# A routed-expert stage: indirect stores of expert outputs, a router in four column groups, and one matrix load behind the first gathers

## The diff under test

- The outputs of sets 0 to 10 are stored by GpSimd with indirect transfers, one for a set; slots without a token get a row number out of bounds and are skipped. The zero fill of the output area in DRAM, early in the kernel, covers all rows (22 x 128, before 11 x 128).
- The router's products go in four column groups of TensorE (k modulo 4), with weights padded to 32 columns. The four partial sums are added by a product with a 0/1 matrix, which also transposes them.
- The squares of the last tile's norm are taken in two halves, straight from the mixer's output sums. Context transposes and products are placed anew among the router's steps.
- The selection matrices' product (last_T) moves from the middle of the first quad to the place before the first gate product.
- The load of the seventh matrix (i == 6) waits also for the four gathers of set 0.

```diff
@@ moe_steps
-        if q == 0:
-            todo.append(("last_T", 0))
@@ loads (SyncE)
             elif i == 6:
                 filled(sp, "sc", turn["sc", "cv"])
+                for j in range(4):
+                    sp.wait_ge(x_first[j], 16)
@@ TensorE
+        def router_product(k, lo, hi):
+            group = slice(32 * (k % 4), 32 * (k % 4 + 1))
+            return mm(buf("mm", n_r)[group, lo:hi], w_rt[:, k, :], xT2[:, k, lo:hi], start=(k < 4), stop=(k >= 4))
...
-        router_three(0, 6)
+        for k in range(KD):
+            drained(pe, "tp", turn["tp", "xT2", k])
+            router_product(k, 0, LAST)
+        cx_transposes(2)
+        cx_transposes(3)
+        cv_products(0, 2)
         pe.wait_ge(xs2_ready, TT)
         for b in range(2):
             ...
-        router_three(6, KD)
+        cv_products(2, 3)
         for k in range(KD):
             drained(pe, "tp", turn["tp", "xT2_last", k // 4])
-            last = mm(buf("mm", n_r)[0:20, LAST:SEQ], w_rt[:, k, :], xT2[:, k, LAST:SEQ], start=(k == 0), stop=(k == KD - 1))
+            last = router_product(k, LAST, SEQ)
...
-            last = transpose(buf("mm", n)[:, t * 20:(t + 1) * 20], logit_T[:, t * P:(t + 1) * P], ident[0:20, 0:20])
+            last = mm(buf("mm", n)[:, t * 20:(t + 1) * 20], logit_T[:, t * P:(t + 1) * P], four_sum[:], start=True, stop=True)
         fill(last, "mm", n)
         gate_row(1)
-        cx_transposes(2)
-        cx_transposes(3)
-        cv_products(0, 3)
+        cv_products(3, 8)
...
-        cv_products(7, CT * KD)
+        cv_products(12, CT * KD)
+        n = turn["mm", "last_T"]
+        ...
+            last = mm(buf("mm", n)[:, t * P:(t + 1) * P], slot_pick[:, c * TT + t, :], ident[:],
+                      start=(c == 0), stop=(c == 1))
@@ ScalarE
-        norm2_squares(TT - 1)
+        t = TT - 1
+        for c in range(2):
+            drained(act, "mm", turn["mm", "w_out", 2 * t + c])
+            ins = S.activation(xs2[:, t, c * CH:(c + 1) * CH], x[:, t, c * CH:(c + 1) * CH], ACT.Square,
+                               accum_out=ssq[:, 0:1] if c == 0 else ssq[:, 4 + t:5 + t])
+        ...
+        cx_copies(2)
+        cx_copies(3)
@@ ScalarE, y_copy
-            drained(act, "sc", n)
-            act.dma_start(y_d[s * P:(s + 1) * P, :], y_sb[:, s % 2, :]).then_inc(y_stored[s % 2], 16)
@@ VectorE
+        drain(V.tensor_scalar(empty, buf("mm", n)[:, 0:SUB_SETS].rearrange("p (s j) -> p j s", j=4), -1.0,
+                              float(2 * ROWS), ALU.is_ge, ALU.mult), "mm", n)
+        drained(dve, "mm", n)
+        for j in range(4):
+            rows = slice(SUB * j, SUB * (j + 1))
+            V.tensor_tensor(y_row[rows, :], empty[rows, j, :], tok_f[rows, :], ALU.add).then_inc(y_row_ready, 1)
+        ...
+        last_picks()
@@ GpSimd
-        pool.dma_start(y_d[(SETS - 1) * P:ROWS, :].rearrange("(p s) n -> p s n", p=P),
-                       ring[:, 2, 0:D].unsqueeze(1).to_broadcast([P, SPILL + 1, D])).then_inc(y_zeroed, 16)
+        pool.dma_start(y_d.rearrange("(p s) n -> p s n", p=P),
+                       ring[:, 2, 0:D].unsqueeze(1).to_broadcast([P, SETS + SPILL, D])).then_inc(y_zeroed, 16)
...
+        def store_set(s):
+            drained(pool, "sc", turn["sc", "down", s])
+            pool.indirect_dma_start(out=y_d, out_offset=bass.IndirectOffsetOnAxis(ap=y_row[:, s:s + 1], axis=0),
+                                    in_=y_sb[:, s % 2, :], in_offset=None, bounds_check=ROWS - 1, oob_is_err=False
+                                    ).then_inc(y_stored[s % 2], 16)
+
+        pool.wait_ge(xq_stored, TT * 16)
+        for s in range(PASSES + 2):
+            gather_set(s)
+        pool.wait_ge(y_row_ready, 4)
+        pool.wait_ge(y_zeroed, 16)
+        for name, s in moe_steps():
+            if name == "x" and PASSES <= s < SETS - 2:
+                gather_set(s + 2)
+            elif name == "down" and s < SETS - 1:
+                store_set(s)
```

More of the change, by code:

```diff
@@ L302, in build @@
     lam = sb("lam", [P, 4])
-    w_rt = sb("w_rt", [P, KD, 20])
+    w_rt = sb("w_rt", [P, KD, 32])
+    four_sum = sb("four_sum", [P, 20])
     b_rt = sb("b_rt", [P, 20])
@@ L324, in build @@
     r_m = sb("r_m", [P, 6, TT])
-    picks = sb("picks", [P, 2, TT, EXPERTS])
+    picks = w_rt[:, 0:4, :].rearrange("p (c t) (h e) -> p c (t h) e", c=2, e=EXPERTS)
     sel_pad = sb("sel_pad", [P, 2 * TT + 1, EXPERTS])
@@ L339, in build @@
     place_f = sb("place_f", [P, 2, TT])
-    tok_f = sb("tok_f", [P, TT])
+    tok_f = sb("tok_f", [P, SETS])
     tok_below = sb("tok_below", [P, TT])
@@ L357, in build @@
     sel = sel_pad[:, TT:2 * TT, :]
-    logit_T = pT[0:20, 0, :]
+    logit_T = pT[:, 0, :]
     last_pick = o_sb[:, 0:512]
@@ L362, in build @@
     idx = o_sb[:, 512:512 + SUB_SETS + 1].bitcast(I32)
+    y_row = o_sb[:, 576:576 + SETS].bitcast(I32)
+    empty = r_a[:].rearrange("p t e -> p (t e)")[:, 0:SUB_SETS].rearrange("p (s j) -> p j s", j=4)
     place = s_buf[:, 0, 0, 384:384 + (TT + 1) * EXPERTS].rearrange("p (t e) -> p t e", e=EXPERTS)
@@ L493, in build @@
     book("sc", "cv")
+    for m in (2, 3):
+        book("tp", "cxT", m)
     for b in range(2):
         book("tp", "xT2_last", b)
-    for m in (2, 3):
-        book("tp", "cxT", m)
     book("mm", "router_T")
@@ L503, in build @@
     book("mm", "ids")
+    book("mm", "last_T")
     for name, m in moe_steps():
@@ L508, in build @@
             book("sc", "down", m)
-        elif name == "last_T":
-            book("mm", "last_T")
     for t in range(TT):
@@ L619, in build @@
     ms_ready = sem("ms_ready")
+    last_ssq_half = sem("last_ssq_half")
     rstd_ready = sem("rstd_ready")
@@ L637, in build @@
     y_zeroed = sem("y_zeroed")
+    idx_ready, y_row_ready = sem("idx_ready"), sem("y_row_ready")
     ids_zeroed, ids_stored = sem("ids_zeroed"), sem("ids_stored")
@@ L1144, in cv_products @@
                 fill(last, "sc", n)
-        pe.wait_ge(w_rt_ready, 1)
+        pe.wait_ge(w_rt_ready, 3)
         n_r = turn["mm", "router_T"]
         claim(pe, "mm", n_r)
[L1149 to L1153, removed]
+        def router_product(k, lo, hi):
+            group = slice(32 * (k % 4), 32 * (k % 4 + 1))
+            return mm(buf("mm", n_r)[group, lo:hi], w_rt[:, k, :], xT2[:, k, lo:hi], start=(k < 4), stop=(k >= 4))
         def gate_row(c):
@@ L1191, in _ @@
         fill(last, "mm", n)
-        cv_products(3, 7)
+        cv_products(8, 12)
         n = turn["mm", "ids"]
@@ L1200, in _ @@
         fill(last, "mm", n)
-        cv_products(7, CT * KD)
+        cv_products(12, CT * KD)
+        n = turn["mm", "last_T"]
+        claim(pe, "mm", n)
+        for i in range(2 * TT):
+            c, t = i % 2, i // 2
+            pe.wait_ge(last_ready, i + 1)
+            last = mm(buf("mm", n)[:, t * P:(t + 1) * P], slot_pick[:, c * TT + t, :], ident[:],
+                      start=(c == 0), stop=(c == 1))
+        fill(last, "mm", n)
         def gate_or_up(m, s):
@@ L1242, in _ @@
                 down(s)
[L1243 to L1251, removed]
         spills = spill_count(pe)
@@ L1660, in _ @@
                     drain(S.copy(xT2[:, 2 * m, 0:LAST], buf("tp", n)[:, 0:LAST]), "tp", n)
-        norm2_squares(TT - 1)
+        t = TT - 1
[3 more added lines that the diff above has]
+                               accum_out=ssq[:, 0:1] if c == 0 else ssq[:, 4 + t:5 + t])
+            if c == 0:
+                ins.then_inc(last_ssq_half, 1)
+            else:
+                ins.then_inc(ssq_ready, 1)
+        cx_copies(2)
+        cx_copies(3)
         n = turn["tp", "xT2_last", 0]
@@ L1667, in _ @@
         filled(act, "mm", n)
-        drain(S.copy(logit_T, buf("mm", n)[0:20, :]), "mm", n)
+        drain(S.copy(logit_T, buf("mm", n)), "mm", n)
         def gate_row_copy(c):
@@ L1680, in _ @@
         gate_row_copy(1)
-        cx_copies(2)
-        cx_copies(3)
         n = turn["sc", "cv"]
@@ L1685, in _ @@
         drain(S.copy(cv_kept, buf("sc", n)), "sc", n)
+        n = turn["mm", "last_T"]
+        filled(act, "mm", n)
+        drain(S.copy(last_pick, buf("mm", n)), "mm", n)
         def y_copy(s):
@@ L1711, in _ @@
                 y_copy(s)
[L1712 to L1715, removed]
         spills = spill_count(act)
@@ L2101, in _ @@
         link(V.tensor_scalar(quarter[:], quarter[:], 4.0 * NO_ROW, None, ALU.add))
-        V.tensor_tensor(w_rt[:], w_rt[:], gain2[:].unsqueeze(2).to_broadcast([P, KD, 20]), ALU.mult).then_inc(w_rt_ready, 1)
+        V.memset(w_rt[:, :, 20:32], 0.0).then_inc(w_rt_ready, 1)
+        V.tensor_reduce(four_sum[:], ident[:].rearrange("p (g c) -> p c g", g=4)[:, 0:20, :], AX.X, ALU.add).then_inc(w_rt_ready, 1)
+        V.tensor_tensor(w_rt[:, :, 0:20], w_rt[:, :, 0:20], gain2[:].unsqueeze(2).to_broadcast([P, KD, 20]),
+                        ALU.mult).then_inc(w_rt_ready, 1)
         dve.wait_ge(lam_exp, 1)
@@ L2164, in _ @@
                     c = int(name[-1])
+                    if (m, c) == (TT - 1, 1):
```

(30 more changed lines are left out.)

## The program it belongs to

```python
x = x + y                                     # first mixer
x = x + hier_moe(rmsnorm(x, norm_ffn[i]), ...)

def hier_moe(x, w_group, b_group, w_router, b_router, w_gate, w_up, w_down):
    logit_g = (xt @ w_group + b_group)        # 4 groups
    g_sel = jnp.argmax(logit_g, -1)
    logit_e = (xt @ w_router + b_router)      # 4 experts in each group
    # the two best experts of the chosen group, with weights
    ...
    y = jnp.zeros_like(xt)
    for g in range(N_GROUPS):
        e = slice(g * EXPERTS_PER_GROUP, (g + 1) * EXPERTS_PER_GROUP)
        h = jax.nn.silu(jnp.einsum('nd,edf->nef', xt, w_gate[e])) * jnp.einsum('nd,edf->nef', xt, w_up[e])
        h = h * combine[:, g, :, None].astype(h.dtype)
        y = y + jnp.einsum('nef,efd->nd', h, w_down[e])
    return y.reshape(B, T, D)
```

## Where the time went without the edit

| | |
|---|---|
| median of 3 runs | 891.64 us (891.13 to 892.61) |
| profiled execution, own time | 891.35 us |
| its span in the trace | 889.6 us |
| PE busy | 876.1 us (98%) |
| DVE, ACT, POOL busy | 463.6, 207.8, 181.3 us |
| DMA | 184.30 MB, mean 207 GB/s |
| chain that ended last | PE 86%, DVE 4%, DMA 3%, POOL 2% |

### Profiler output for the unedited kernel

The page is one execution under the profiler, slowest core; times in us unless marked ns, Lnnn a source line. Parts: engine busy times, 40 slices in busy tenths (PEclk is TensorE's granted clock), DMA queues, the critical chain, the costliest instruction groups (busy, mean ns, idle before and its releaser), DMA issues.

```text
span 889.6 us, 13643 instructions
## 1 busy us (share of the span) xinstructions
PE 876.1 (98%) x5554; PEld 500.4 (56%) x5554; DVE 463.6 (52%) x1014; ACT 207.8 (23%) x457; POOL 181.3 (20%) x164
## 2 busy tenths in 40 slices
PE   8999999999999989999999999999999999999998
PEld 5588875455665543333333333344688888866653
DVE  2764542457673356640941923548635542354756
ACT  2211213345554220010010010014201111543330
POOL 3212221000002036041041010033201303096000
PEclk9999999999999999999999999999999999999999
DMA  9945549224010749999999999971382101610002
GB/s 327 335 114 190 190 157 387 96 95 190 1 48 0 282 156 338 386 420 421 424 424 421 426 425 428 404 272 48 111 159 94 62 24 59 212 62 1 1 1 95
DMA packets 54831, 184.30 MB, mean 207 GB/s; under 512 B 15048, under 2 KB 15716, under 8 KB 48496
## 3 DMA queue, kind: packets, MB, share of 16 engines
q1 hardware_dynamic: 46368, 162.41, 48.6%
q0 software_dynamic: 4912, 14.18, 4.4%
q10 hardware_dynamic: 3488, 6.82, 2.0%
HBM read 168.70 MB, written 16.79 MB: 209 GB/s over the span
## 4 chain that ended last, share of the span: by engine, by line
PE 86%; DVE 4%; DMA 3%; POOL 2%; issue 2%; ACT 2%; SPq 0%; POOLq 0%; DVEq 0%; ACTq 0%
PE psum L1012 21%; PE psum L1216 16%; PE psum L1231 9%; PE psum L1114 6%; PE psum L916 5%; PE psum L1062 4%; PE psum L1039 4%; PE psum L1483 3%; PE psum L1368 2%; PE psum L1321 2%; PE psum L1076 2%; PE psum L1093 2%; PE psum L1430 2%; PE psum L1464 1%; PE psum L975 1%
## 5 line engine op out<-in xcount | busy, mean ns | idle before, releaser
L1216 PE MATMUL psum<-ring,buf_a 128*32 128x512 f32 x1296 | 165.9, 592 | 1.5 <-issue 1.5
L1216 PEld LDWEIGHTS psum<-ring,buf_a 128*32 128x32 f32 x1296 | 50.5, 110 | 95.4 <-issue 93.5
L2804 POOL DMA_INDIRECT buf_b<-xq_d,o_sb x48 | 53.2, 1109 | 159.3 <-DVE buf_a L2330 126.9
L2358 DVE TENSOR_TENSOR pT<-buf_d,psum 32x128 f32<-32x128 f32 x128 | 49.5, 387 | 67.6 <-PE psum L1216 65.9
L1231 PE MATMUL psum<-ring,s_buf 128*32 128x512 f32 x672 | 83.4, 592 | 0.0
L2735 POOL TENSOR_TENSOR qk_st<-qk_st,half 128x8 f32<-128x8 f32 x26 | 43.6, 1678 | 160.2 <-DVE qk_st L2424 74.4
L1012 PE MATMUL psum<-ring,buf_a 128*128 128x256 f32 x320 | 70.9, 380 | 0.0
L1978 DVE TENSOR_TENSOR s_buf<-s_buf,psum 128x512 f32<-128x512 f32 x52 | 35.3, 685 | 61.2 <-PE psum L1012 58.7
L1012 PE MATMUL psum<-ring,buf_b 128*128 128x256 f32 x288 | 64.8, 380 | 0.0
L1012 PEld LDWEIGHTS psum<-ring,buf_a 128*128 128x128 f32 x320 | 60.1, 190 | 8.2 <-issue 0.4
L1012 PEld LDWEIGHTS psum<-ring,buf_b 128*128 128x128 f32 x288 | 53.9, 190 | 7.5 <-issue 0.6
(11 more groups left out here) (336 smaller groups left out, 1324.1 us busy)
## 6 DMA issues: line engine op xcount, KB each, us to landing
ring<-in_moe_w_up SPq DMA_DIRECT2D x14, 2048.0 KB, 17.2
ring<-in_moe_w_down SPq DMA_DIRECT2D x14, 2048.0 KB, 16.6
ring<-in_moe_w_gate SPq DMA_DIRECT2D x13, 2048.0 KB, 14.5
ring<-in_w_in SPq DMA_DIRECT2D x7, 2048.0 KB, 14.7
ring<-in_w_ada SPq DMA_DIRECT2D x6, 2048.0 KB, 9.4
ring<-in_da_w_in SPq DMA_DIRECT2D x5, 2048.0 KB, 15.9
buf_c<-in_moe_w_gate SPq DMA_DIRECT2D x3, 2048.0 KB, 13.4
y_d<-ring POOLq DMA_DIRECT2D x1, 5632.0 KB, 22.1
```

The costliest lines, as they stand in the source:

```text
L1216: last = mm(buf("mm", n)[rows, :], x_part[:, j, k, :], moe_weights(moe_load(q, m, r), KD)[:, k, :], start=(k == 0), stop=(k == KD - 1))
L2358: last = V.tensor_tensor(hid[s % 2][SUB * to:SUB * (to + 1), j * P:(j + 1) * P].rearrange("p (k a) -> p k a", k=FC), sg[s % 3][rows, colum ...
L2804: pool.indirect_dma_start(out=xg[:, s % 2, j * 256:(j + 1) * 256], out_offset=None, in_=xn_quarters, in_offset=bass.IndirectOffsetOnAxis(a ...
```

## Forecast, written ahead of the run

TensorE was taken to bound the kernel, its start set by a chain from last norm to first gathers. Gathers +0.2 us, selection products -2.0 us and the rest 0 summed to -1.8 us: 889.8 us, range 886.8 to 892.4.

## Measured

Change in run time: +1.3%.

The kernel became slower: 903.98 us (901.78 to 905.21) against 892.12 us of the kernel before on the same chip, ratio 1.0126 with a 95% interval of 1.0108 to 1.0145. The traced execution took 904.98 us, span 903.2 us, 13.6 us longer than before. TensorE's busy time is nearly the same (876.7 against 876.1 us), because two things cancel in it: the router's work is about 5 us shorter, and some products ran at a lower clock and took 5.9 us longer. The rest of the loss is waiting.

What follows compares the result with a forecast made beforehand.

Steps and rivals of the forecast that it cites:

- where the queue would hurt: GpSimd's queue of stores, gathers and spill branches delays the combining gather by 4 us: 894 us; slower had chance 0.14.
- the stores' move: Expert stage: TensorE bounds it, so fewer stored bytes buy nothing there by themselves.
- TensorE waits almost nowhere there: Expert products: TensorE waits almost nowhere, so only TensorE work removed, or an earlier start, counts.
- Router: Four column groups: 1.7 us estimated for each of two batches, context work fills the saving; router ends about 0.3 us earlier.
- The eight products that add the partial sums: Router's end: eight summing products in place of four transposes cost some 0.5 us more.
- The first gate product: Start of the expert products: with the gathers, about as before, +0.2 us; 1.5 us of idle time already stood before it.
- Moved selection products: The 16 selection products (1.98 us) leave the expert stage for the wait for the gathers: -2.0 us.
- Fewer stored bytes buy nothing: Expert products: TensorE bounds them, so fewer stored bytes gain nothing by themselves, although the DMA engines are full too.
- Zero fill: Early zeroing of the output area: the larger fill falls where the DMA is idle, 0.
- a longer end of the stage: Last store to combining gather: indirect store pays about 1 us of GpSimd issue, moves a third fewer bytes: even, 0.

## Review

### Why the prediction failed

I forecast 889.8 us (886.8 to 892.4), a gain; measured were 903.98 us, a loss of 1.3%. The main cause of the loss: the change moved the stores of expert outputs to GpSimd, in front of gathers that TensorE needs. Sets 5, 8 and 11 came late, TensorE waited 4.65, 2.99 and 4.12 us for them, 11.8 us in all, and the products after these waits took 4.0 us longer, because the clock was at its lower level for some microseconds after the first and the third (the three stretches of 256 products took 29.37, 27.68 and 29.37 us, where 27.47 us each had been the rule). With the stores put back alone the kernel took 892.76 us; with the indirect stores kept and only each gather put one store earlier it took 889.96 us.

- **Three effects had to add up.** In the kernel before, the rows of set 5 were ready 7.9 us before TensorE asked for them. With the rest of the change but plain stores and early gathers it was 5.2 us, mostly because TensorE asked 2.1 us earlier. With GpSimd waiting in the stores' places without storing it was 0.5 us; that kernel took 891.51 us. The stores in the same DMA queue turned this into a delay: the gathers landed 13.7 us after their last issue instead of 9.9 us, and one store's issue of 1.3 us stood ahead of them, 5.1 us together, which gives the 4.5 us of delay. With the indirect stores but the gathers issued one store earlier, the landing took 12.3 us and 2.6 us were in hand.
- **The queue.** The Trainium skill (DMA: Bandwidth & Descriptors, section SWDGE vs HWDGE vs iDMA) says that only one software queue is allocated for the DMAs that GpSimd issues, and that a DMA engine takes turns between its queues. The 13.7 against 9.9 us agree with gathers waiting behind stores in one queue; the order of packets within it was not read out here. Whether the queue itself is the cause, or the indirect form of the stores, is therefore not shown.
- **The step that failed: where the queue would hurt.** I named GpSimd's queue as the way to a slower kernel, but at the end of the stage, as a delay of 4 us before the gather that combines the outputs. There it cost nothing: from the last needed output to the first combining gather 8.1 us passed, 8.6 us before. Inside the stage I had put the stores' move at nothing: I had read "TensorE waits almost nowhere there" as "nothing there can come late", and not looked at how much reserve each gather had before TensorE asked for it. That step cost 11.8 us of waits and 4.0 us of lower clock.
- **Router: the mechanism was mis-sized.** I took the 16 last router products as bound by their weight loads at 0.11 us each and expected 1.7 us in four column groups. They took 0.57 us, 0.036 us each. The router's last product ended 1.5 us earlier than before (307.4 against 308.9 us), where I had forecast 0.3 us. The eight products that add the partial sums took 0.80 us where the four transposes had taken 0.42 us, close to the 0.5 us more that I had put. The first gate product started 1.0 us earlier (330.78 against 331.77 us), where I had forecast 0.2 us later.
- **Moved selection products: right, but not all kept.** Their 2.0 us left the expert stage. But the work saved in the router, less these products, widened TensorE's idle time before the first gate product from 1.5 to 4.07 us, and the clock was granted at 0.50 right behind it: the first 384 gate and up products took 43.85 us against 41.92 us before (331.77 to 373.69), 1.9 us back. With plain stores they took 43.10 us; filling that wait with 3.6 us of further products kept the clock at 1.00, and they ended 1.5 us earlier. The Trainium skill (TensorE: Matmul & The Clock Gate, Part 1) gives 1.2 GHz as the idle level; the 0.50 agrees.
- **"Fewer stored bytes buy nothing": too strong.** With the other parts in place and plain stores, TensorE waited 2.8 us in all for matrices, in a stage where the DMA moves 418 to 426 GB/s; with indirect stores and early gathers it waited for none, and the kernel was 2.8 us faster (889.96 against 892.76 us). The order of the gathers does not explain this by itself: with plain stores and late gathers TensorE still waited 2.1 us for matrices, and that kernel took 891.51 us. The kernel before had plain stores and no such wait; that the reserve of its loads was used up by TensorE's earlier and shorter work fits, but no run shows it.
- **Zero fill: right.** Twice the rows (11,264 KB) landed in 35.6 us instead of 22.1 us, in a stretch where TensorE was busy for the same 59.25 of 60 us (130 to 190 us). The DMA was not idle there, as I had written, but had room: its share was 0.53 before and 0.76 after.

The account of the span, from the chains before and after: start of the first gate product -1.0, selection products and the down products around them -2.1, low clock at the start +1.9, three waits +11.8, low clock behind them +4.0, the last quad's gate and up products -0.2 (they had taken 41.39 us before), and -0.8 from the last down product ahead of the combining gathers to TensorE's next transposes. Together that is the measured +13.6 us. What the gate on the seventh matrix's load and the norm's squares in halves did by themselves was not tried.

The kernel with the gathers put one store earlier came to 889.96 us, beside my 889.8, but that is in part luck. In its trace the earlier start (-0.7 us) and the moved products (-2.1 us) are nearly offset by the low clock at the start (+1.1 us) and a longer end of the stage (+1.3 us); my sum had no term for the first and had put the second at nothing. The traced execution itself is no faster than the one before (span 889.4 against 889.6 us), so where the 2.2 us between the medians come from is open.

### What to carry to other kernels

When a DMA is moved to another engine, look at what that engine issues in program order behind it, and work out for each of those transfers how long before its use it was ready; a transfer that nobody waits for may have 8 us in hand or none, and each saving elsewhere that lets the consumer ask earlier takes some of it. Put the transfer that the next product needs ahead of the store that merely has to be done some time. And when a wait of TensorE grows through work saved ahead of it, read the granted clock behind the wait: part of the saving may be given back there.

### What the runs showed of the hardware

- TensorE's granted clock was 0.50 to 0.64 in stretches of 3.4 to 4 us behind waits of 4.07, 4.65 and 4.12 us, and stayed at 1.00 behind one of 2.99 us. In that trace each of the three cost 1.9 us. In three other traces a wait of 4.01 to 4.08 us in the first one's place cost 1.1 to 1.2 us by the same comparison, with a granted clock of 0.57 to 0.59 behind it.
- Sixteen float32 products of 128 columns took 1.75 us in one column group (weights 20 wide) and 0.57 us in four (32 wide); the sixteen of 384 columns took 1.43 us in four, where twelve had taken 3.98 us in one.
- The last of set 5's four gathers landed 13.7 us after its issue with two sets' indirect stores ahead of it in the same queue and 12.3 us with one, and 9.0 to 9.9 us with plain stores in ScalarE's queue, with the DMA near full in all cases (420 to 424 GB/s from 390 to 410 us).
